# Output projection: token columns taken as 512 and 32 in place of 272 and 272

## The diff under test

In the output projection's jobs alone, the two matmuls that cover the 544 tokens take columns 0 to 512 and 512 to 544, in place of 0 to 272 and 272 to 544. The number of matmuls and of weight loads, their order and their operands stay as they were. The PSUM tiles in the two banks become 512 and 32 wide, and VectorE's addition of the residual, one instruction over both banks before, becomes two, the second of which raises the semaphore. The branch projections and the MLP keep 272 and 272.

```diff
+EVEN_PARTS = (slice(0, HALF), slice(HALF, TOK))
+TOK_PARTS = (slice(0, SEQ), slice(SEQ, TOK))
...
+                parts = TOK_PARTS if JOBS[n][0] == "out" else EVEN_PARTS
                 for k in ks if ks else range(kts):
                     a, z = k == 0, k == kts - 1
-                    for h in range(2):
-                        c = slice(h * HALF, (h + 1) * HALF)
-                        pe.matmul(ps[:, b + h, 0:HALF], whi[:, k], hi[k][:, c], start=a, stop=False)
-                        pe.matmul(ps[:, b + h, 0:HALF], whi[:, k], lo[k][:, c], start=False, stop=False)
-                    for h in range(2):
-                        c = slice(h * HALF, (h + 1) * HALF)
-                        mm = pe.matmul(ps[:, b + h, 0:HALF], wlo[:, k], hi[k][:, c], start=False, stop=z)
+                    for h, c in enumerate(parts):
+                        w = c.stop - c.start
+                        pe.matmul(ps[:, b + h, 0:w], whi[:, k], hi[k][:, c], start=a, stop=False)
+                        pe.matmul(ps[:, b + h, 0:w], whi[:, k], lo[k][:, c], start=False, stop=False)
+                    for h, c in enumerate(parts):
+                        w = c.stop - c.start
+                        mm = pe.matmul(ps[:, b + h, 0:w], wlo[:, k], hi[k][:, c], start=False, stop=z)
...
-                x = h2(xT3[:, JOBS[n][1]])
-                dve.scalar_tensor_tensor(x, pair(bank_of(n)), 0.5, x, ALU.mult, ALU.add).then_inc(s["evac_v"], 1)
+                x, b = xT3[:, JOBS[n][1]], bank_of(n)
+                dve.scalar_tensor_tensor(x[:, 0:SEQ], ps[:, b, 0:SEQ], 0.5, x[:, 0:SEQ], ALU.mult, ALU.add)
+                dve.scalar_tensor_tensor(x[:, SEQ:TOK], ps[:, b + 1, 0:NS], 0.5, x[:, SEQ:TOK], ALU.mult,
+                                         ALU.add).then_inc(s["evac_v"], 1)
```

## What the kernel has to compute

```python
def token_mixing(x, ...):
    ...
    merged = (g[:, :, 0] * (o_a @ w_branch_a) + g[:, :, 1] * (o_b @ w_branch_b)
              + g[:, :, 2] * (o_c @ w_branch_c))
    return x + merged @ w_out, a_k, a_v, i_k, wkv_new, shift_new

def sq_relu_mlp(x, norm_g, w_up, w_down):
    h = rmsnorm(x, norm_g) @ w_up
    return x + jnp.square(jax.nn.relu(h)) @ w_down
```

## Baseline

| quantity | value |
|---|---|
| time, median of 2 runs | 1284.05 us (1283.81 to 1284.28) |
| span of the profiled execution | 1280.0 us |
| granted TensorE clock, mean of the span | 0.992 of full speed |
| PE (matmul) busy | 1206.3 us, 94% |
| PEld (weight load) busy | 1075.2 us, 84% |
| VectorE busy | 707.1 us, 55% |
| ScalarE busy | 407.8 us, 32% |
| chain that ended last | PE 80%, DVE 10%, SP queue 4%, ACT 3%, issue 3% |

### Profiler output for the unedited kernel

One profiled execution on the slowest core, in us unless ns is written; L12 is line 12 of the kernel. 1 busy time (PEld: TensorE's weight loads), 2 busy tenths in 40 slices (PEclk: granted clock), 3 DMA queues, 4 the chain that ended last, 5 costly groups with the idle time before them and its releaser, 6 DMA issues.

```text
span 1280.0 us, 25157 instructions
## 1 busy us (share of the span) xinstructions
PE 1206.3 (94%) x10594; PEld 1075.2 (84%) x10594; DVE 707.1 (55%) x1126; ACT 407.8 (32%) x792; POOL 87.8 (7%) x148
## 2 busy tenths in 40 slices
PE   7999988889999999999999989999999999999994
PEld 5658765577777788898888889999999999999994
DVE  6799998433342753663574377755444444444445
ACT  2111444344223342352443332342333133132120
POOL 1100000011130430011001020000000000000000
PEclk9999999989999999999999999999999999999998
DMA  9121634142300130140132135631122212212211
GB/s 338 42 105 66 211 118 156 78 165 72 140 10 1 68 136 16 62 143 19 61 110 97 36 121 192 240 119 67 67 99 99 99 67 100 100 67 99 99 34 70
DMA packets 39506, 127.64 MB, mean 100 GB/s; under 512 B 5234, under 2 KB 17522, under 8 KB 30178
## 3 DMA queue, kind: packets, MB, share of 16 engines
q1 hardware_dynamic: 36674, 120.95, 27.0%
q0 software_dynamic: 1440, 4.56, 1.1%
q10 hardware_dynamic: 1280, 0.53, 0.2%
HBM read 111.88 MB, written 14.13 MB: 98 GB/s over the span
## 4 chain that ended last, share of the span: by engine, by line
PE 80%; DVE 10%; SPq 4%; ACT 3%; issue 3%; DMA 1%; DVEq 0%; ACTq 0%
PE ps L949 13%; PE ps L948 13%; PE ps L952 13%; PE ps L976 8%; PE ps L985 5%; PE ps L1340 4%; PE ps L987 4%; PE ps L986 4%; SPq L588 2%; PE ps L1291 2%; SPq L587 2%; DVE R L2055 2%; DVE small L2054 1%; PE ps L1077 1%; DVE small L2120 1%
## 5 line engine op out<-in xcount | busy, mean ns | idle before, releaser
L560 ACT ACTIVATE wh<-land 128x1024 fp32r<-128x1024 f32 (+1 forms) x120 | 116.2, 970 | 184.7 <-PE ps L952 184.6
L570 DVE TENSOR_TENSOR wl<-land,wh 128x1024 fp32r<-128x1024 f32 (+1 forms) x120 | 135.3, 1128 | 26.7 <-ACT wh L560 25.9
L976 PE MATMUL ps<-xn,ring 128*128 128x272 f32 x576 | 148.4, 400 | 0.0
L948 PE MATMUL ps<-xhi,wh 128*128 128x272 f32 x512 | 138.2, 288 | 2.3 <-DVE wl L570 1.2
L949 PE MATMUL ps<-hl,wh 128*128 128x272 f32 x512 | 138.2, 289 | 0.0
L949 PE MATMUL ps<-xlo,wh 128*128 128x272 f32 x512 | 138.1, 289 | 0.0
L948 PE MATMUL ps<-hh,wh 128*128 128x272 f32 x512 | 138.1, 288 | 0.0
L976 PEld LDWEIGHTS ps<-xn,ring 128*128 128x128 f32 x576 | 104.1, 190 | 24.3 <-issue 6.2
L985 PE MATMUL ps<-xhi,wh 128*128 128x272 f32 x384 | 121.3, 316 | 1.3 <-ACT pb L1652 1.3
L987 PE MATMUL ps<-xhi,wl 128*128 128x272 f32 x384 | 110.8, 289 | 0.0
L986 PE MATMUL ps<-xlo,wh 128*128 128x272 f32 x384 | 110.6, 288 | 0.0
(11 more groups left out here) (417 smaller groups left out, 2334.2 us busy)
## 6 DMA issues: line engine op xcount, KB each, us to landing
land<-in_slabs SPq DMA_DIRECT2D x48, 1024.0 KB, 4.8
ring<-in_slabs SPq DMA_DIRECT2D x17, 1024.0 KB, 6.9
gates<-R SPq DMA_DIRECT2D x24, 272.0 KB, 2.2
merge<-gates SPq DMA_DIRECT2D x24, 272.0 KB, 4.2
land<-in_slabs SPq DMA_DIRECT2D x12, 512.0 KB, 4.0
xT<-in_mks SPq DMA_DIRECT2D x8, 512.0 KB, 4.9
R<-in_kv SPq DMA_DIRECT2D x24, 128.0 KB, 2.1
pb<-in_kv SPq DMA_DIRECT2D x24, 128.0 KB, 2.0
```

Source lines behind the costliest of these rows:

```text
L560: act.activation(hi, src, ACT.Copy).then_inc(s["weights_hi"], 1)
L570: eng.tensor_tensor(lo, src, hi.bitcast(F32), ALU.subtract).then_inc(s["weights_lo"], 1)
L948: pe.matmul(ps[:, b + h, 0:HALF], whi[:, k], hi[k][:, c], start=a, stop=False)
L976: mm = pe.matmul(ps[:, b, 0:HALF], W[:, k, c0_:c0_ + w], xn3[:, k, cols], start=a, stop=z)
```

## Expected

TensorE was taken to bound the output projection: per k 3 x 225 + 3 x 110 = 1005 ns against 750, times 64 makes 16.3 us on top of 1284 us. Predicted 1301 us, between 1295 and 1306.

## On the chip

Slower: a run takes 1.4% more time than it did.

| | before | after |
|---|---|---|
| time, median of 2 runs | 1284.05 us | 1301.38 us (1301.33 to 1301.43) |
| ratio | | 1.014 (95% interval 1.0121 to 1.016) |
| span of the profiled execution | 1280.0 us | 1299.5 us |
| granted TensorE clock | 0.992 | 0.990 |
| PE / PEld busy | 1206.3 / 1075.2 us | 1227.7 / 1087.0 us |

The account below looks back on a forecast made before the run.

Parts of the forecast that it names:

- TensorE bounds the output projection: Output projection: TensorE paces it, 0.75 us per k, 125 ns per 272-column matmul; the change does not shorten streaming.
- A 32-column matmul costs its successor's load: Output projection: 32 columns do not hide the next weight load, so each such matmul costs 0.11 us.
- A 512-column matmul costs 225 ns: Output projection: a 512-column matmul hides the next load and costs its streaming, taken as 225 ns, between 216 and 235.
- the forecast sum: Output projection: 3 x 225 + 3 x 110 = 1005 ns per k against 750, 255 ns; times 64, 16.3 us.
- Weights may load no faster than 125 ns: Output projection: if fp32r weights load no faster than today's 125 ns pace, the change costs 3 us more.
- the low figures: Output projection: low end of the estimated costs, said to make the loss 3 us less.
- VectorE adds the residual in two instructions: Output projection's residual addition: two instructions, only the last job's waited for, perhaps 0.1 us.
- Nothing gives the time back: Behind the output projection: the MLP is paced by TensorE too and weight splitting has slack, so no time returns.
- The strongest rival: Output projection: loads issued further ahead hide behind 32 columns; k stays 750 ns, time 1284 us; no separate chance given.

## Looking back

### Why the prediction was right, and which term was too small

The main cause of the 17.3 us (1284.05 to 1301.38 us) is this: TensorE loads the weights of a matmul while the one before it streams. A load of 128 weight columns takes 0.11 us, and 32 token columns stream in 0.03 us or less, so the load behind each 32-column matmul is exposed, 192 times. A pair of 512 and 32 columns takes 0.235 + 0.11 us, where two of 272 columns took 0.25 us. Below, a k means the six matmuls of one 128-row block of the contraction, three such pairs; the output projection has 64. With those exposed loads cut to 32 weight columns, in 48 of the 64 k, the kernel took 1288.93 us; with the three other loads of each of these k cut in the same way, the ones behind 512 columns, it took 1302.97 us. Width alone is not the cause: with 304 and 240 columns the kernel took 1283.45 us, against 1283.94 us for the kernel before on the same chip, where a loss in proportion to the width beyond 272 would be 2.3 us.

- *TensorE bounds the output projection, at 125 ns for a 272-column matmul and 0.75 us for a k.* Right: with the number of matmuls and of columns unchanged, the k grew to 1.03 us, and 64 times 0.28 us is 18 us, against 17.3 us timed.
- *A 32-column matmul costs its successor's load, 0.11 us.* Right. The figure came from another stage of the kernel before, at 84 us, where f32 matmuls of 512 and 32 columns alternate. In the output projection the distance from load to load behind a 32-column matmul is 0.11 us. It is no least time of a matmul: with 32 weight columns behind it the same matmul took 0.03 us.
- *A 512-column matmul costs 225 ns.* This term was too small. It lay between 216 ns, taken from modelled durations of which one was bf16 (379 ns; an fp32r matmul of 512 columns that waits for nothing is drawn 393 ns in the kernel after), and 235 ns, scaled from the 125 ns of 272 columns. Measured are 0.23 to 0.24 us, about 235 ns, the scaled figure: 10 ns more, 192 times, 1.9 us. That moves the forecast sum from 16.3 us to 18.2 us, and the measured k gives 18 us. The timed 17.3 us lies between the two sums, so that the forecast of 1301 us came within 0.4 us is partly luck.
- *Weights may load no faster than 125 ns, 3 us more; with the low figures, 3 us less.* The first was not needed: 0.11 us held. The second was reckoned too wide: 216 in place of 225 ns, 192 times, takes off 1.7 us.
- *VectorE adds the residual in two instructions in place of one, which costs perhaps 0.1 us, as only the last job's are waited for.* Right: the one wait for them grew from 1.0 to 1.1 us; 690 and 180 ns stand in place of 724.
- *Nothing gives the time back.* Right: the MLP behind the stage lasts the same 388.1 us before and after.
- *The strongest rival: loads issued further ahead, so that they hide behind 32 columns too and the time stays at 1284 us.* It did not happen: each load started as the matmul just before its own began to stream, or up to 0.09 us after that matmul's drawn start, never two matmuls ahead.

The profiled spans differ by 19.5 us, 2 us more than the times. The output projection itself, from its first matmul to the MLP's first, grew by 17.8 us (49.46 to 67.22). The traces show about 0.7 us more ahead of it, where the change does nothing (the stage's first matmul starts at 824.46 us before and 825.17 after), and about 1 us behind the last of the MLP's matmuls (18.0 us from their last start to the end before, 19.0 after), so the times are the better measure.

The Trainium skill, "TensorE: Matmul & The Clock Gate", section "LDWEIGHTS (loading the stationary operand)", has the load go with the columns of the weights, P / 1.2 ns, from which an estimate is 107 ns for 128 and 27 ns for 32. The traces agree: from load to load it was 0.11 us behind a 32-column matmul, and 0.03 us where the load had 32 columns, which bounds that load from above. The Trainium skill, "TensorE: Matmul & The Clock Gate", section "Back-to-back issue gap", gives a sustained 131 ns for a matmul of 512 columns; these fp32r matmuls took 0.23 to 0.24 us, and the measurement decides.

### What to carry to other kernels

When every matmul brings its own weights, as here, cost a matmul as the larger of its streaming and the load of the next matmul's weights, and split the moving columns so that no part streams for less than a load: here 304 and 240 columns cost no more than 272 and 272, while 400 and 144 cost 7.3 us and 512 and 32 cost 17.3 us. A remainder is better spread over the parts than left as a short last one. Read the pace from the starts of the weight loads, since the wait for weights is drawn inside the matmul's duration and shows as busy.

### What the runs showed of the hardware

- Streaming of these fp32r matmuls was 0.46 ns a column from 272 to 512 columns (125 ns, 0.18 us for 400, 0.23 to 0.24 us for 512) at a granted clock of 1.00 in the output projection. No fixed part shows that a wider matmul would have saved: 125 ns scaled from 272 to 512 columns is 235 ns.
- A load is drawn 188 ns long with 128 weight columns and, where it was cut to 32, 108 to 112 ns long, but the next load followed after 0.11 and 0.03 us: drawn loads overlap as drawn matmuls do, and some 80 ns of the drawn length is not the engine's pace.
- Loads of the full 128 x 128 array hid entirely under a 512-column matmul that used the full array too: the distance behind it was 0.23 to 0.24 us with a 128-column load as with a 32-column one.
